# A hybrid RWKV-7, HGRN2 and latent-attention layer on eight cores: four pieces of work moved to other places of the same program

### What is the reference?

```python
h = rmsnorm(x) * (1 + sc1) + sh1
u_rw, u_hg, u_mla, u_gate = split(h @ w_in)

# RWKV-7, 8 heads of 64
u = u + (token_shift(u) - u) * mu
r, k, v, wl, al, gl = split(u)
w = -softplus(-(w0 + tanh(wl) @ w2)) - 0.5
decay = exp(-exp(w))
a = sigmoid(a0 + al @ a2)
kk = k * k_k
kk = kk / max(sqrt(sum(kk * kk)), 1e-12)          # the key norm, by head
k = k * (1 + (a - 1) * k_a)
# step over tokens, St is 64 x 64 for each head
St = St * w_t + (St @ a_t) b_t + v_t k_t          # a = -kk, b = kk * a
y_t = St @ r_t

# HGRN2, 4 heads of 128
p = softmax(hgrn_lb, axis=0)
lb = cumsum(p, axis=0) - p[0]                      # the lower bounds
f = lb + (1 - lb) * sigmoid(fz)
key = (1 - lb) * sigmoid(-fz)
log_f = log(max(f, 1e-30))

# then latent attention, the gated sum of three projected branches, w_out,
# x = x + g1 * (...), and x = x + g2 * conv_glu_ffn(...), a last rmsnorm
```

### What was edited?

Four edits, with the same operations on the same data. (1) The steps of the first key norm, all ten of which stood behind the read-out of tile x = 2, stand behind those of x = 2 (steps 0 to 4: a maximum and four reciprocals), x = 3 (5), x = 8 (6, 7) and x = 9 (8, 9). (2) The four operations for the HGRN lower bounds move from ahead of the first read-out to behind the first `hats`, and ScalarE's exponential for them moves to just ahead of `decays(0)`. (3) In each round the products of y that need no state are issued ahead of the wait for the last state, the ones that need it behind. (4) In the last round VectorE reaches the first `point()` behind the maximum of HF and before the copies and memsets of the HGRN preparation; in the other rounds nothing stands between the two calls either way.

```diff
@@ -932,12 +932,14 @@
                     if c < CHUNKS - 2:
                         point()
 
+                for h in range(2):
+                    hs, b = slice(64 * h, 64 * h + 64), ps[4 + h]
+                    pe.matmul(b[hs, 0:W], WY[:, 1, h, 1, 64:128], RBK[:, h, 0, :], start=True, stop=False)
+                    pe.matmul(b[hs, 0:W], VTK[:, PAIRS - 1, hs], RBK[:, h, 1, :], start=False, stop=True)
                 pe.wait_ge(sem("state_ready"), 8 * j + 8)
                 pe.wait_ge(sem("q_ready"), j + 1)
                 for h in range(2):
                     hs, b = slice(64 * h, 64 * h + 64), ps[4 + h]
-                    pe.matmul(b[hs, 0:W], WY[:, 1, h, 1, 64:128], RBK[:, h, 0, :], start=True, stop=False)
-                    pe.matmul(b[hs, 0:W], VTK[:, PAIRS - 1, hs], RBK[:, h, 1, :], start=False, stop=True)
                     for c in range(2):
                         ch = CHUNKS - 2 + c
                         q = pe.matmul(b[hs, 64 * c:64 * c + 64], YH[hs, 64 * ch:64 * ch + 64], QT[hs, 64 * c:64 * c + 64],
@@ -1291,9 +1293,6 @@
             stage(0)
             shift_or_high(len(OPEN_BLOCKS) - 1)
             stage(1)
-            act.wait_ge(sem("small_set"), 3)
-            act.activation(small[:, 44:48], small[:, 40:44], ACT.Exp).then_inc(sem("small_read"), 1)
-
 
             act.wait_ge(sem("rw_mixed"), 1)
             act.activation(LORA[0:64, :], LORA[0:64, :], ACT.Tanh).then_inc(sem("lora_in"), 1)
@@ -1323,6 +1322,8 @@
             for i in range(8, N_RW):
                 stage_after(i)
                 if i == N_RW - 4:
+                    act.wait_ge(sem("small_set"), 3)
+                    act.activation(small[:, 44:48], small[:, 40:44], ACT.Exp).then_inc(sem("small_read"), 1)
                     decays(0)
             for j in range(RW_TILES):
                 def token_major(n, bank):
@@ -1634,12 +1635,14 @@
             dve.tensor_copy(hwin[:], xn[:, :, W0 - HALO:T]).then_inc(sem("h_window"), 1)
 
             dve.tensor_tensor(small[:, 40:44], col(V_LB, 4), col(V_LB, 4), sub).then_inc(sem("small_set"), 1)
-            dve.wait_ge(sem("small_read"), 4)
-            link(dve.reciprocal(small[:, 56:60], small[:, 44:48]))
-            link(dve.tensor_tensor(small[:, 60:64], small[:, 56:60], small[:, 44:48], mul))
-            link(dve.tensor_tensor(LBV, small[:, 60:64], small[:, 60:64], sub))
-            link(dve.tensor_scalar(OMLB, LBV, -1.0, 1.0, mul, add))
-
+
+            def lower_bounds():
+
+                dve.wait_ge(sem("small_read"), 4)
+                link(dve.reciprocal(small[:, 56:60], small[:, 44:48]))
+                link(dve.tensor_tensor(small[:, 60:64], small[:, 56:60], small[:, 44:48], mul))
+                link(dve.tensor_tensor(LBV, small[:, 60:64], small[:, 60:64], sub))
+                link(dve.tensor_scalar(OMLB, LBV, -1.0, 1.0, mul, add))
 
             def chunks(v):
                 return v.rearrange("p (c t) -> p c t", c=CHUNKS)
@@ -1706,11 +1709,11 @@
                     dve.wait_ge(sem("lora_read"), 8)
                 for j in {0: (0,), 3: (1,), 8: (2,), 9: (3,)}.get(x, ()):
                     dve.tensor_tensor_scan(DEC[:, j, :], SCR, DEC[:, j, :], 0.0, mul, add).then_inc(sem("log_summed"), 1)
-                if x == 2:
-                    for k in range(KEY_STEPS):
-                        key_norm(0, k)
+                for k in {2: range(5), 3: (5,), 8: (6, 7), 9: (8, 9)}.get(x, ()):
+                    key_norm(0, k)
                 if x == 10:
                     hats(0)
+                    lower_bounds()
 
             last = LAST.unsqueeze(2).broadcast_to([P, CHUNKS, CH])
 
@@ -1813,6 +1816,9 @@
                         q = dve.tensor_scalar(HK[:, h, :], HK[:, h, :], OMLB[:, h:h + 1], None, mul)
                     link(q)
                     link(dve.tensor_scalar(HF, HF, 1e-30, None, ALU.max))
+                point()
+                if j + 1 == RW_TILES:
+
                     dve.tensor_copy(HFW, HF[:, :, W0:T])
                     dve.tensor_copy(HKW, HK[:, :, W0:T])
                     dve.memset(KN[0], 0.0)
@@ -1821,7 +1827,6 @@
                     dve.memset(SUFW, 1.0).then_inc(sem("hg_factors"), 1)
                     dve.wait_ge(sem("hg_factors"), 1)
                     dve.wait_ge(sem("tok_turned"), 4 * RW_TILES)
-                point()
                 point()
 
                 dve.wait_ge(sem("mn_done"), j + 1)
```

### Where does the old version spend its time?

The page is one execution under the profiler, slowest core; times in us unless marked ns, Lnnn a source line. Parts: engine busy times, 40 slices in busy tenths (PEclk is TensorE's granted clock), DMA queues, the critical chain, the costliest instruction groups (busy, mean ns, idle before and its releaser), DMA issues.

```text
span 556.4 us, 15026 instructions; the slowest of 8 cores (545.9 to 556.4 us)
## 1 busy us (share of the span) xinstructions
PE 498.6 (90%) x6712; PEld 350.2 (63%) x6712; DVE 278.2 (50%) x610; ACT 172.2 (31%) x309; POOL 46.2 (8%) x30
## 2 busy tenths in 40 slices
PE   0798999899998999899889989999899899999993
PEld 0446767677756776577657756667455566777662
DVE  0648575884643354234544572496855221544521
ACT  4264343322331233124222512244654112111110
POOL 0002440330011000200030002000100000000000
PEclk9999999999997999699999989999999999999998
DMA  7999933433287227821693257406669999999992
GB/s 221 332 293 279 224 97 87 140 106 125 78 230 226 78 78 215 242 79 39 191 273 108 74 176 211 149 1 134 204 221 277 323 295 334 298 322 309 340 320 84
DMA packets 87478, 108.70 MB, mean 195 GB/s; under 512 B 11100, under 2 KB 57718, under 8 KB 87415
## 3 DMA queue, kind: packets, MB, share of 16 engines
q1 hardware_dynamic: 86695, 105.52, 62.4%
q10 hardware_dynamic: 720, 2.23, 1.4%
HBM read 107.48 MB, written 0.26 MB: 194 GB/s over the span
## 4 chain that ended last, share of the span: by engine, by line
PE 63%; DMA 12%; DVE 10%; ACT 6%; SPq 5%; issue 3%; DVEq 0%; ACTq 0%
PE bank L672 13%; DMA wring<-in_w_in 8%; PE bank L677 6%; PE bank L619 6%; PE bank L621 5%; PE bank L620 5%; PE bank L628 4%; DMA arena<-in_ffn_w_down 4%; SPq L485 3%; PE bank L603 3%; PE bank L840 2%; PE bank L877 2%; PE bank L856 2%; PE bank L977 1%; SPq L488 1%
## 5 line engine op out<-in xcount | busy, mean ns | idle before, releaser
L619 PE MATMUL bank<-hhi,whi 128*128 128x512 f32 (+1 forms) x152 | 64.3, 423 | 5.0 <-DVEq L1695 4.0
L569 POOL TENSOR_TENSOR wlo<-wring,whi 128x1024 fp32r<-128x1024 f32 (+1 forms) x18 | 42.3, 2356 | 302.2 <-ACT whi L1192 302.2
L621 PE MATMUL bank<-hhi,wlo 128*128 128x512 f32 (+1 forms) x152 | 60.0, 395 | 0.0
L620 PE MATMUL bank<-hlo,whi 128*128 128x512 f32 (+1 forms) x152 | 59.9, 394 | 0.0
L672 PE MATMUL bank<-arena,late 128*64 128x256 f32 x352 | 41.4, 383 | 0.5 <-issue 0.5
L1192 ACT ACTIVATE whi<-wring 128x1024 fp32r<-128x1024 f32 (+1 forms) x19 | 19.2, 1032 | 64.1 <-PE bank L621 30.4
L619 PEld LDWEIGHTS bank<-hhi,whi 128*128 128x128 f32 (+1 forms) x152 | 28.2, 185 | 12.4 <-DVEq L1695 4.6
L672 PEld LDWEIGHTS bank<-arena,late 128*64 128x64 f32 x352 | 24.2, 137 | 13.8 <-issue 3.3
L621 PEld LDWEIGHTS bank<-hhi,wlo 128*128 128x128 f32 (+1 forms) x152 | 28.4, 187 | 6.9
L1783 DVE TENSOR_TENSOR arena<-bank,const 128x256 f32<-128x256 f32 x20 | 8.5, 425 | 47.6 <-PE bank L856 47.6
L620 PEld LDWEIGHTS bank<-hlo,whi 128*128 128x128 f32 (+1 forms) x152 | 28.3, 186 | 4.7
(11 more groups left out here) (359 smaller groups left out, 893.9 us busy)
## 6 DMA issues: line engine op xcount, KB each, us to landing
wring<-in_w_in SPq DMA_DIRECT2D x20, 1024.0 KB, 7.3
wring<-in_ada_w SPq DMA_DIRECT2D x19, 1024.0 KB, 6.9
arena<-in_ffn_w_up SPq DMA_DIRECT2D x36, 512.0 KB, 13.9
wring<-in_w_in SPq DMA_DIRECT2D x16, 512.0 KB, 6.5
arena<-in_ffn_w_down SPq DMA_DIRECT2D x7, 1024.0 KB, 22.9
arena<-in_ada_w SPq DMA_DIRECT2D x5, 1024.0 KB, 13.6
arena<-in_w_out SPq DMA_DIRECT2D x4, 1024.0 KB, 14.5
wring<-in_ffn_w_up SPq DMA_DIRECT2D x8, 512.0 KB, 12.9
```

Source lines behind the costliest of these rows:

```text
L569: pool.tensor_tensor(split_part(wlo, u, i), by_k(g)[:, :, m0:m1], split_part(whi, u, i).bitcast(F32), ALU.subtract).then_inc(sem("w_lo"), 1)
L619: pe.matmul(o, hi[:, k, :], hhi[:, k, :], start=k == 0, stop=False)
L620: pe.matmul(o, hi[:, k, :], hlo[:, k, :], start=False, stop=False)
L621: q = pe.matmul(o, lo[:, k, :], hhi[:, k, :], start=False, stop=k == depth - 1)
```

### How fast was the old version?

| what | value |
|---|---|
| time, three runs | 564.34, 568.17, 561.31 us; median 564.34 us |
| span of the profiled execution, slowest core (7) | 556.4 us |
| spans of its other cores | 545.9 to 555.5 us |
| granted TensorE clock, core 2 (545.9 us) | 0.993 of full speed |
| granted TensorE clock, cores 3 and 5 (554.3, 555.5 us) | 0.970, 0.971 |
| granted TensorE clock, core 7 | 0.977 |
| TensorE busy | 498.6 us, 90% |
| VectorE busy | 278.2 us, 50% |
| ScalarE busy | 172.2 us, 31% |
| GpSimd busy | 46.2 us, 8% |
| DMA | 108.70 MB, mean 195 GB/s |
| TensorE's share of the chain that ended last | 63% |

### What did the forecast say?

The prediction took TensorE, busy for 90% of the span, to bound the kernel where the change acts; 1.1 + 2.2 + 2.2 + 1.8 - 0.5 = 6.8 us of gain led to 557.5 us, from 553 to 562 us.

### Faster or slower?

Run time went down by 1.0%.

The changed kernel took 555.21 us in the median of five runs, the kernel before 566.15 us beside it: a ratio of 0.9895, with a 95% interval from 0.9858 to 0.9933. That is 1.05% faster, 5.9 us of 566.15, and by the interval between 3.8 and 8.0 us. The ratio leaves disturbed runs out on both sides, so it is not the quotient of the two medians, which lie 10.9 us apart; the profiled execution of after is such a run, and in parts of its feed-forward stage all cores had a lower granted clock (0.81 on core 7) where those of before had 1.00.

What follows compares the result with a forecast made beforehand.

Steps and rivals of the forecast that it cites:

- faster by over 1%: Whole kernel: chance 0.60 for this case, against 0.37 within 1% and 0.03 for slower by over 1%.
- the y products: End of each round: products needing no state, put before the wait for the last state, cover it; 2.2 us in four tiles.
- What bounds the kernel: Where the change acts: TensorE bounds, busy 90% of the span; an edit can win only its short waits for VectorE.
- Each part is worth at most the gap that it closes: All parts: no arithmetic is removed, only VectorE and TensorE reordered, so no gain exceeds the TensorE gap closed.
- Lower bounds away from the first read-out: Before the projections: taking the four operations from in front of the read-out that TensorE awaits gives 1.1 us.
- Their cost in the new place: Behind the first hats: lower bounds of 0.8 us delay the read-out leading to mask work, partly hidden; 0.5 us taken off.
- Key norm spread over four tiles: Fourth window tile: its read-out comes 3.2 us earlier, closing a 2.2 us gap; moved steps fit beside later tiles; 2.2 us.
- Read-out amid the HGRN preparation: HGRN preparation: the read-out right behind the maximum closes the gate matmuls' wait, 1.8 us.
- Nothing behind would eat it: Behind the edits: the summed gain of 6.8 us should be kept through the rest of the kernel.
- The feed-forward stage: Feed-forward part: its weight stream is released by TensorE and VectorE, so its start should come earlier by the whole gain.
- The rival, a lower granted clock: Whole kernel: denser TensorE losing 0.02 more clock pays some 8 us, ending near 566 us; slower by over 1%: chance 0.03.

### Why was the prediction right in sign and size, and by which steps?

The forecast was 557.5 us, from 553 to 562 us, with faster by over 1% as the likeliest case. The kernel took 555.21 us, ratio 0.9895 (0.9858 to 0.9933), so faster, by 1% or somewhat less or more. The main cause of the gain is the y products, those products of the outputs y that need no state: put side by side ahead of the wait for the last state, they shorten the end of each RWKV round, from its last state product to the next round's first products, from 2.44 to 1.06 us, and that of the last from 3.51 to 2.01 us, 5.6 us in all. All figures of these stretches are at full clock, 2.4 GHz. Alone, that edit gave a ratio of 0.9921 (0.9850 to 0.9993). The other three parts were measured in their stretches only; the runs without the y edit are too scattered to show their gain in the whole time.

- **What bounds the kernel.** "Each part is worth at most the gap that it closes" was the step that failed. It is true of a wait that is covered, but the y edit also changed the order of matmuls. With the products still behind the wait but those of both heads together, the round end fell to 1.66 us although nothing was hidden: four matmuls took 0.45 us where two had taken 0.43, and of the products with the states eight took 0.46 us where four had taken 0.44. With one head's products ahead and nothing grouped it fell to 1.86 us. The wait is worth 0.58 us a round and the overlap 0.78 us; only the first was in the sum, at 2.2 us for four rounds, where the edit won 5.6.
- **Lower bounds away from the first read-out.** Forecast 1.1 us, measured 1.2 (39.7 to 38.5 us from the first weight tile to the head sums of the keys). Their cost in the new place was put at 0.5 us and came to 0.24 (41.8 to 42.0 us): an addition of VectorE that leads to TensorE's next step is held up by GpSimd's subtraction and ends 0.55 us behind it in both kernels (122.47 and 120.03 us), so most of the delay ahead of it is hidden. The two operations before, then after, on core 7:

```profile
119.52 2.40 POOL L569 TENSOR_TENSOR wlo<-wring,whi 128x1024 fp32r<-128x1024 f32 x1 [3.04 <-ACT whi L1192]
121.18 1.29 DVE L1769 TENSOR_TENSOR arena<-arena,const 128x512 f32<-128x512 f32 x1
```

```profile
117.10 2.39 POOL L569 TENSOR_TENSOR wlo<-wring,whi 128x1024 fp32r<-128x1024 f32 x1 [3.92 <-ACT whi L1194]
118.69 1.34 DVE L1772 TENSOR_TENSOR arena<-arena,const 128x512 f32<-128x512 f32 x1
```

- **Key norm spread over four tiles.** Forecast 2.2 us, measured 2.5 (32.2 to 29.7 us from the head sums to round 0), the same with this edit alone.
- **Read-out amid the HGRN preparation.** Forecast 1.8 us by closing that wait. The wait closed, but TensorE then reached the first state product 1.35 us before the state was there. The edit shortens this stretch from 7.0 to 6.38 us where the clock had held, so by 0.6 us, and from 8.6 us where it had fallen, so by 2.2 us. The size was near on six of eight cores, for a reason that was not in the sum: behind the wait the gate matmuls had run at half clock, 1.2 GHz, for 3.4 us (1.98 us for a set that takes 1.08), and with this edit alone no core did. On three of eight cores a like stretch then came some 15 us later, at 1.7 us; with the y edit in place as well none did.
- **Nothing behind would eat it.** In part wrong. The local gains add to 1.2 - 0.2 + 2.5 + 5.6 + 0.6 = 9.7 us with no change of the clock. From the first weight tile to the head sums of y the median core won 9.5 us (299.5 to 290.0), of which the clock is about 2.5 us (8.5 us lost before, 6.0 after, as an estimate from the granted clock) and the rest 7.7 us (291.3 to 283.6; medians do not add up exactly). The missing 2.0 us stand in idle time of TensorE in the middle rounds: that for which the profile names no engine grew from a median of 2.6 to 4.4 us a core, that of the modulation sums behind ScalarE's read-outs from 6.5 to 6.9. TensorE's gaps between round 0 and the end of round 3 sum to 16.3 us before and 15.9 after in the median, though 2.7 us of waits were closed there (2.2 and 0.5): nearly all was paid again elsewhere, and what was kept is busy time, the overlap, and some clock. It need not be so: with only one head's y products ahead the gaps sum to 13.7 us. The unnamed idle time lies, in all eight programs measured, at the same four places of TensorE's order, none behind a wait of the program, so it is no wait for another engine. At the one in round 1, amid a loop of transposes, it grew from 0.5 to 1.5 us a core; it was 1.5 with the y products put back and the other parts kept, and 0.8 with the key norm alone. At the one in round 3, amid products with the unit matrix, it grew from 0.7 to 1.7 us; it was 1.8 with the y products alone moved, and 1.8 with them grouped but behind the wait. What TensorE lacks at these places stays open, and the lower bounds were not tried alone.
- **The feed-forward stage.** That the early gain would reach the end stands: with the y edit alone all eight cores kept 177.1 or 177.2 us from the head sums of y to the first down product, with the y products put back four cores did, and the two whose granted clock was 0.81 for 99 us took 189 us. The 179.8 us in the profile of after hold shorter stretches of that kind, which cost its cores 1.0 to 5.7 us.
- **The rival, a lower granted clock.** It did not decide, but it was there. Up to the head sums of y the clock cost less after than before. Over the whole span the slowest core of the profile had 0.960 where that of before had 0.977, and the eight cores 0.972 in the mean where they had 0.980; all five runs of after lie between 0.968 and 0.977. With the y products alone moved, the three fastest runs had 0.980 to 0.983, and the four fastest of the kernel before beside them 0.977 to 0.980, so that edit shows no lowering. In the feed-forward stage it moved within one run of one program by more than any part of this change. Whether the whole change lowers it there stays open.

The forecast gain was 6.8 us and the measured one is 5.9 (3.8 to 8.0), with a forecast time 2.3 us above the measured median. That it came that near is luck: misses of opposite sign met, 3.4 us too little for the y products against 1.2 us too much for the read-out at full clock, and nothing set aside for idle time that returns or for the clock of the feed-forward stage.

### What carries over to other kernels?

When an edit moves matmuls, look at what then stands next to what, not only at the wait that is covered: small matmuls of one shape that write different partitions went at once when they stood side by side, and one after the other with matmuls of another shape between them, and grouping them was worth more (0.78 us) than hiding them (0.58 us). Price a closed wait from the next thing that the engine will wait for: here 1.84 us of wait became 1.35 us of another. And a gap can cost more than its own length, through what the clock does behind it. Idle time to which the profile gives no releaser is worth placing in the program first: here it stood where the program waits for nothing.

### What did the runs show of the hardware?

- A pause of 1.84 us was often followed by 3.4 us at half clock (1.2 GHz) on an engine that is otherwise near 90% busy, and not always: 25 of 40 cores with the pause, none of 24 that had none there, and only a pause of 1.35 us a few microseconds on. The Trainium skill, "TensorE: Matmul & The Clock Gate", section "What's actually happening", says that the clock is gated by how busy the engine has been of late and that activity releases it; what the traces show fits that: 1.98 against 1.08 us for the same eight matmuls, behind the pause and without one. What tips it one way or the other on cores with the same pause, no run here shows.
- There was also a granted clock between the two levels, for 4 to 15 us at a time after, alike within each pair of neighbouring cores (5.1 us on cores 0 and 1, 15.2 us on cores 4 and 5). Core 7 after, in the feed-forward stage:

```profile
462.00:472.00 10.00, 10.00 (x130) 6.56 (x123) 4.64 (x13) 2.57 (x4) 0.00 (x0) 0.81 0.97 287
```

It came and went with the run, not with the program: with the y products put back, cores 0 and 1 had it for 99 us and the other six not at all in this stage, cores 2 and 3 of the same die among them.
- A VectorE subtraction of four elements per partition took 2.35 us, at 51.2 us before as at 50.6 us after. Both times it ended within 0.02 us of GpSimd's running subtraction (53.49 and 52.91 us), and so it is on all eight cores of both profiles. So what holds VectorE up ahead of the first read-out is, by this, GpSimd, though no run moved GpSimd's work, and taking the lower bounds away could only free what came behind it. Core 7, before:

```profile
50.34 3.15 POOL L569 TENSOR_TENSOR wlo<-wring,whi 128x1024 fp32r<-128x1024 f32 x1 [49.89 <-ACT whi L1192]
51.15 2.35 DVE L1636 TENSOR_TENSOR small<-vec 128x4 f32<-128x4 f32 x1
```
